# Splitting the pool mixer's tasks in two, interleaving the heads of the cross-attention, and moving the convolution's column fix to VectorE in a decoder block on eight cores

## The chip, the cores and the metric

One Trainium2 chip runs the kernel on its eight cores, one batch entry of 4096 tokens per core; the cores exchange nothing. A core has TensorE (PE in the profile, its weight loads PEld), VectorE (DVE), ScalarE (ACT), GpSimd (POOL) and SyncE (SP), each with its own in-order queue of instructions, and they wait for each other through semaphores. PE writes its results to PSUM, which has eight banks; everything else stands in SBUF. The metric is the device time of the slowest core in microseconds.

## The reference

One decoder block in three parts, each with a norm ahead of it and a residual sum behind it. The first part mixes a pooled half (running means over 2, 4, 8 and 16 tokens, then a 128x128 matrix per group) with a causal attention of 8 heads that selects 3 earlier blocks of 256 keys and the own one; the second is a cross-attention of 4 heads of 256 over 256 memory tokens, with normalised queries and keys; the third a feed-forward network with a causal convolution of three taps ahead of a gated product.

```python
# pool mixer, per group g of width w
outs.append((c - c_prev) / cnt[None, :, None] - uf[..., sl])
mixed = jnp.einsum('bsgc,gcd->bsgd', pooled, pool_w)
return mixed.reshape(B, S, POOL_WIDTH) * pool_scale
...
# cross-attention
q = (h @ w_xq).reshape(B, S, XATTN_HEADS, XATTN_HEAD_DIM)
q = _rms_norm(q, xq_norm_g)
s = jnp.einsum('bshd,bmhd->bhsm', q, k) * (XATTN_HEAD_DIM ** -0.5)
p = jax.nn.softmax(s, axis=-1)
return jnp.einsum('bhsm,bmhd->bshd', p, v).reshape(B, S, D_MODEL) @ w_xo
...
# feed-forward
up = conv(h @ w_up, conv_w) + conv_b
gate, val = up[..., :D_FF], up[..., D_FF:]
return (silu(gate) * val) @ w_down
```

## The kernel before

Each core walks over eight tiles of 512 tokens; features lie on the 128 partitions and tokens along the row. A class `Tracker` emits every instruction in program order and adds the semaphore waits that its operands need, so the order of the code is the order on each engine's queue, and all matmuls show as L197, all other operations as L193, DMA issues as L202. What tells operations apart in the profile are the tiles' names: `WR` the four slots of streamed weights, `HT` the normalised input, `XT` the residual, `SQR` squares for a norm, `PT` attention probabilities, `SCR` scratch in float32, `BFA` the bfloat16 region that holds in turn queries, `MIX`, `XQ`, `XO` and the feed-forward's products `ACTT`, `ps` a PSUM bank.

Weights come in pieces in a fixed list, four slots deep. `w_get` takes the next piece, and `w_flush` issues the load of a further one from POOL's queue as soon as PE has finished with the slot; POOL's elementwise operations stand in the same queue between these loads. Banks are handed out in rotation from named pools (line 407): `g` has banks 0 to 6, `n` bank 7, `x` 0 to 3, `y` 4 to 7, `bg` 3 and 5.

A tile goes through these stages:

1. Norm, key and query projections with rotation, value projection, block selection (lines 493 to 593).
2. Attention (lines 599 to 684). Its steps run over 8 heads and 4i+4 key chunks in tile i. Step n issues the scores of step n (a matmul `ps<-BFA,KT`, on the diagonal chunks a mask matmul as well), their exponential on ACT (`PT<-ps`) and, two steps behind, the product with the values (`ps<-PT,VA`). At a head's last value product DVE takes the reciprocal of the sums (1x512), and two steps later `fin` spreads it over 64 partitions with a matmul of one row (`ps<-SCR,ONE`), copies it and multiplies. At four of the steps, one fifth of the loop apart, `u_task(g)` (line 601) does one group of the pool mixer: a projection of 8 matmuls into bank 3, a copy of it to `UB` on ACT, on DVE g+1 additions of shifted rows and a scaled difference into `PL`, then the matmul `ps<-SCR,PW` of `PL` into bank 5 and its scaled copy to `MIX` on ACT.
3. Output projection and residual sum, with the sum of squares for the next norm (lines 690 to 698).
4. Cross-attention (lines 700 to 738). For each of the four heads: a query projection of 16 matmuls into two banks (`proj_fm`), then `rms_sum`: two squares on ACT, two matmuls with ones into a third bank, Ln and Exp on ACT, and two multiplications on DVE that read the two projection banks and write `XQ`. When all four are done, for each head: scores for two halves of the memory, two exponentials, a matmul pair with ones for the denominators, the reciprocal (128x512) on DVE, and two products with the values, each scaled by DVE into `XO`. Then the projection `xo`.
5. Feed-forward (lines 740 to 821). `up_pair(j)` projects 256 gate and 256 value features (32 matmuls into four `g` banks); `pre_chunk` takes the convolution's three taps, the third on ACT, two on DVE, and writes the first and last two columns to `ZZ`; ACT applies Silu, POOL multiplies into `ACTT`. The first two columns of each feature need the tile before: `fix_cols01` (line 772) computes them anew for several chunks at once, in 6 + 6 short operations on POOL, a Silu on ACT and a product into `ACTT`. It is called after pairs 0 to 5, after pairs 6 and 7, and after pairs 8 to 10. `down(0)` over the first 12 chunks stands behind the second call, `down(1)` over the other 10 behind the third.

## Time and profile before

| | |
|---|---|
| median of the 2 runs shown | 3974.74 us (3925.05 to 4024.44) |
| the profiled execution | 3950.86 us |
| its span, on the slowest core | 3949.8 us (the cores: 3875.1 to 3949.8) |
| PE busy | 2892.4 us, 73% |
| DVE busy | 1760.8 us, 45% |
| ACT busy | 1538.4 us, 39% |
| POOL busy | 720.8 us, 18% |
| chain that ended last | PE 52%, DVE 22%, DMA 8%, issue 8%, ACT 7%, POOL 2% |

The shares are averages over stages of different kinds. No engine is busy throughout, so the place to look is the idle time of PE inside each stage, and the operation that ended it.

### The profile page before, as it was taken

How to read it: one execution, taken by the hardware profiler on the slowest of the kernel's cores; microseconds unless marked ns; L12 is line 12 of the kernel's file. 1: busy time of each engine (PE TensorE's matmuls, PEld its weight loads, DVE VectorE, ACT ScalarE, POOL GpSimd, SP SyncE). 2: the span in 40 equal slices, each digit the busy share in tenths (PEclk: the TensorE clock that was granted, in tenths of full speed). 3: DMA queues.
4: the chain of work that ended last, by engine and by line, in shares of the span. 5: the costliest groups of instructions: out<-in, count | busy, mean ns of one | idle time of the engine just before them, and what ended most of it. 6: DMA issues, size and time to landing. Idle time of an engine off the chain costs nothing.

```text
span 3949.8 us, 42103 instructions; the slowest of 8 cores (3875.1 to 3949.8 us)
## 1 busy us (share of the span) xinstructions
PE 2892.4 (73%) x11120; PEld 1126.0 (29%) x11120; DVE 1760.8 (45%) x2715; ACT 1538.4 (39%) x3330; POOL 720.8 (18%) x974
## 2 busy tenths in 40 slices
PE   3668756786667757787677866778668789688788
PEld 1223322232322322232222322223222223222233
DVE  3645354454435453363534535236352255422353
ACT  2323233243433235342453425544256433266332
POOL 1003400052002400033000430003300014100033
PEclk9678876898778978888788988789877778677777
DMA  8336931497126960379303892037920259610379
GB/s 116 43 48 86 135 57 16 59 121 114 27 37 77 118 94 6 48 88 145 45 11 43 101 139 38 10 44 94 147 38 6 27 71 112 100 17 6 43 86 112
DMA packets 563252, 269.50 MB, mean 68 GB/s; under 512 B 190928, under 2 KB 544464, under 8 KB 562896
## 3 DMA queue, kind: packets, MB, share of 16 engines
q0 software_dynamic: 540960, 227.87, 49.7%
q1 hardware_dynamic: 22064, 38.95, 3.3%
q8 instruction: 100, 1.64, 0.2%
q14 instruction: 128, 1.05, 0.1%
HBM read 477.84 MB, written 16.78 MB: 125 GB/s over the span
## 4 chain that ended last, share of the span: by engine, by line
PE 52%; DVE 22%; DMA 8%; issue 8%; ACT 7%; POOL 2%; DVEq 1%; ACTq 0%; POOLq 0%; SPq 0%
PE ps L197 52%; DVE SCR L193 15%; DMA WR<-w_down 4%; ACT SCR L193 3%; ACT SQR L193 2%; DMA WR<-w_up 2%; DVE BFA L193 1%; DMA XT<-xT 1%; DMA yT<-OST 1%; DVE XT L193 1%; POOL SCR L193 1%; DVE KT L193 1%; ACT PT L193 1%; POOL BFA L193 1%; DVE BB L193 1%
## 5 line engine op out<-in xcount | busy, mean ns | idle before, releaser
L197 PE MATMUL ps<-HT,WR 128*128 128x512 bf16 (+1 forms) x4160 | 1086.6, 418 | 115.0 <-DVE HT L193 89.4
L197 PE MATMUL ps<-BFA,WR 128*128 128x512 bf16 x2432 | 664.7, 436 | 206.6 <-DMA WR<-w_down 80.0
L193 ACT ACTIVATE PT<-ps 128x512 bf16<-128x512 f32 x1216 | 627.5, 563 | 365.9 <-PE ps L197 357.3
L197 PEld LDWEIGHTS ps<-HT,WR 128*128 128x128 bf16 x4160 | 430.2, 104 | 743.7 <-issue 438.9
L193 DVE SCALAR_TENSOR_TENSOR SCR<-ps,VEC,SCR 128x510 f32<-128x510 f32 x704 | 511.8, 747 | 226.6 <-ACT ZZ L193 167.0
L193 DVE RECIPROCAL SCR<-ps 1x512 f32<-1x512 f32 (+1 forms) x96 | 322.2, 3356 | 511.1 <-PE ps L197 506.9
L197 PE MATMUL ps<-PT,VA 128*65 128x512 bf16 (+3 forms) x1152 | 517.8, 450 | 16.7 <-ACT PT L193 14.3
L197 PE MATMUL ps<-BFA,KT 80*128 80x512 bf16 (+3 forms) x1152 | 516.5, 457 | 4.1 <-ACT BFA L193 4.1
L197 PEld LDWEIGHTS ps<-BFA,WR 128*128 128x128 bf16 x2432 | 258.2, 108 | 600.8 <-issue 444.3
L193 ACT ACTIVATE SCR<-ps,VEC 128x512 f32<-128x512 f32 x352 | 273.7, 780 | 384.4 <-PE ps L197 383.9
L193 ACT ACTIVATE SQR<-XT 128x512 bf16<-128x512 f32 x192 | 119.4, 628 | 693.4 <-DVE XT L193 428.3
L193 DVE TENSOR_TENSOR XT<-ps,XT 128x512 f32<-128x512 f32 x192 | 132.6, 692 | 442.4 <-PE ps L197 442.3
L197 PE MATMUL ps<-SQR,CB 128*128 128x512 bf16 (+1 forms) x336 | 134.4, 405 | 220.0 <-ACT SQR L193 215.4
L193 ACT ACTIVATE SCR<-SCR 128x512 f32<-128x512 f32 (+3 forms) x325 | 194.1, 597 | 239.5 <-DVE SCR L193 129.4
L202 POOL DMA_DIRECT2D WR<-w_up x176 | 156.4, 889 | 672.1 <-PE ps L197 622.2
L193 POOL TENSOR_TENSOR BFA<-SCR 128x512 bf16<-128x512 f32 (+3 forms) x200 | 229.6, 1148 | 149.1 <-ACT ZZ L193 103.1
L197 PEld LDWEIGHTS ps<-PT,VA 128*65 128x65 bf16 x1152 | 152.6, 133 | 315.6 <-issue 298.3
L202 POOL DMA_DIRECT2D WR<-w_out x32 | 28.0, 874 | 1139.0 <-PE ps L197 1139.0
L197 PE MATMUL ps<-SCR,ONE 1*64 1x512 f32 x128 | 100.8, 880 | 146.1 <-DVE SCR L193 146.1
L193 DVE SCALAR_TENSOR_TENSOR HT<-XT,VEC,SCR 128x512 bf16<-128x512 f32 x192 | 129.4, 747 | 141.9 <-ACT SCR L193 141.9
L197 PEld LDWEIGHTS ps<-BFA,KT 80*128 80x128 bf16 x1152 | 132.1, 115 | 153.3 <-issue 144.1
L193 ACT ACTIVATE SQR<-ps 128x512 bf16<-128x512 f32 (+1 forms) x136 | 79.1, 582 | 238.1 <-PE ps L197 237.9
(73 smaller groups left out, 1872.4 us busy)
## 6 DMA issues: line engine op xcount, KB each, us to landing
WR<-w_up POOLq DMA_DIRECT2D x176, 512.0 KB, 7.5
WR<-w_in POOLq DMA_DIRECT2D x64, 512.0 KB, 8.2
WR<-w_down POOLq DMA_DIRECT2D x64, 384.0 KB, 8.5
WR<-w_down POOLq DMA_DIRECT2D x64, 320.0 KB, 7.7
XT<-xT SPq DMA_DIRECT2D x64, 256.0 KB, 7.7
WR<-w_out POOLq DMA_DIRECT2D x32, 512.0 KB, 5.8
WR<-w_xq POOLq DMA_DIRECT2D x32, 512.0 KB, 6.0
WR<-w_xo POOLq DMA_DIRECT2D x32, 512.0 KB, 5.8
```

Of the source, the lines that this page charges most:

```text
L193: return self._emit(eng, eng, 1, lambda: getattr(e, meth)(out, *args, **kw), reads, [out])
L197: return self._emit("pe", "pe", 1, lambda: e.matmul(out, lhsT, rhs, start=start, stop=stop), [lhsT, rhs], [out], inc=inc)
L202: return self._emit(q, semkey, 16, lambda: e.dma_start(out=out, in_=in_), [in_], [out], waiter=q)
```

## The change

Four edits:

- `u_task` ends with `PL`. A new `u_task2` does the matmul with `PW` and the copy to `MIX`, five steps of the attention loop later.
- The query projection of a cross-attention head is issued ahead of the norm of the head before it. The projections take their banks from pool `x`, the norm's sums from `y`.
- In the cross-attention the scores of a head are issued ahead of the denominators and products of the head before it, with scores in `x` and the rest in `y`.
- The thirteen short operations of `fix_cols01` other than its Silu go to DVE.

```diff
--- before.py
+++ after.py
@@ -624,6 +624,8 @@
             if i == 0:
                 tr.op("dve", "tensor_tensor", TMP16, src[:, 16:32], INVC[:, g * 16:(g + 1) * 16], op=ALU.mult)
                 tr.op("dve", "tensor_tensor", PL[:, 0:16], TMP16, UB[:, 16:32], op=ALU.subtract)
+
+        def u_task2(g):
             mb = bank("bg")
             tr.mm(mb[:, :], PW[:, g, :], PL, start=True, stop=True, inc=True)
             tr.op("act", "activation", MIX[:, g, :], mb[:, :], AF.Copy, scale=vcol(V_PSC + g))
@@ -635,11 +637,10 @@
         steps = [(h, kt) for h in range(8) for kt in range(nkt)]
         LA = 2
         deferred = []
-        bg_at = {(g + 1) * len(steps) // 5: g for g in range(4)}
-        if not T_BG:
-            bg_at = {}
-            for g in range(4):
-                u_task(g)
+        bg_at = {}
+        for g in range(4):
+            bg_at[(g + 1) * len(steps) // 5] = (u_task, g)
+            bg_at[(g + 1) * len(steps) // 5 + 5] = (u_task2, g)
 
         def qk(n):
             h, kt = steps[n]
@@ -679,7 +680,7 @@
             while deferred and deferred[0][0] <= n - LA:
                 deferred.pop(0)[1]()
             if n in bg_at:
-                u_task(bg_at[n])
+                bg_at[n][0](bg_at[n][1])
         while deferred:
             deferred.pop(0)[1]()
 
@@ -700,33 +701,52 @@
         if STOP_AFTER in ("B", "C"):
             nacc.finish(float(D), R_N)
             xnorm_apply(XT, V_GX, HT, T)
-            for hd in range(4):
-                wt = w_get(f"xq{hd}")
-                xs = proj_fm(wt, 2, hrhs, T)
-                rms_sum(xs, T, ONES, 256.0, R2s[hd % 2])
+            def finish_xq(hd, xs):
+                rms_sum(xs, T, ONES, 256.0, R2s[hd % 2], pool="y")
                 for dc in range(2):
                     tr.op("dve", "scalar_tensor_tensor", XQ[:, hd * 2 + dc, :], xs[dc], vcol(V_XQG + dc), R2s[hd % 2],
                           op0=ALU.mult, op1=ALU.mult)
+
+            prev = None
             for hd in range(4):
+                wt = w_get(f"xq{hd}")
+                xs = proj_fm(wt, 2, hrhs, T, pool="x")
+                if prev is not None:
+                    finish_xq(*prev)
+                prev = (hd, xs)
+            finish_xq(*prev)
+
+            def xsc(hd):
                 pslots = []
                 for mt in range(2):
-                    sb_ = bank()
+                    sb_ = bank("x")
                     for dc in range(2):
                         tr.mm(sb_[:, :], XK[:, hd * 2 + dc, mt * 128:(mt + 1) * 128], XQ[:, hd * 2 + dc, :],
                               start=(dc == 0), stop=(dc == 1), inc=(dc == 1))
                     slot = (hd * 2 + mt) % 4
                     tr.op("act", "activation", PT[:, slot, :], sb_[:, :], AF.Exp, scale=1.0 / 16.0)
                     pslots.append(slot)
-                db = bank()
+                return pslots
+
+            def xpv(hd, pslots):
+                db = bank("y")
                 for mt in range(2):
                     tr.mm(db[:, :], ONES, PT[:, pslots[mt], :], start=(mt == 0), stop=(mt == 1), inc=(mt == 1))
                 tr.op("dve", "reciprocal", RDEN, db[:, :])
                 for dch in range(2):
-                    ob = bank()
+                    ob = bank("y")
                     for mt in range(2):
                         tr.mm(ob[:, :], XV[:, mt, (hd * 2 + dch) * 128:(hd * 2 + dch + 1) * 128], PT[:, pslots[mt], :],
                               start=(mt == 0), stop=(mt == 1), inc=(mt == 1))
                     tr.op("dve", "tensor_tensor", XO[:, hd * 2 + dch, :], ob[:, :], RDEN, op=ALU.mult)
+
+            prev = None
+            for hd in range(4):
+                ps_ = xsc(hd)
+                if prev is not None:
+                    xpv(*prev)
+                prev = (hd, ps_)
+            xpv(*prev)
             nacc = RmsAcc(KC, T, ONES, "n") if STOP_AFTER == "C" else None
             for jj in range(4):
                 wt = w_get(f"xo{jj}")
@@ -776,15 +796,15 @@
                     lo, hi = base + c0, base + c1
                     pa = (FXA if base == 0 else FXB)[:, 0:n, :]
                     tmp = FXT[:, 0:n, :]
-                    tr.op("pool", "tensor_tensor", pa, ZR[:, lo:hi, 2:4], WB[2][:, lo:hi, :], op=ALU.mult)
-                    tr.op("pool", "tensor_tensor", tmp, ZR[:, lo:hi, 1:3], WB[1][:, lo:hi, :], op=ALU.mult)
-                    tr.op("pool", "tensor_tensor", pa, pa, tmp, op=ALU.add)
-                    tr.op("pool", "tensor_tensor", tmp, ZR[:, lo:hi, 0:2], WB[0][:, lo:hi, :], op=ALU.mult)
-                    tr.op("pool", "tensor_tensor", pa, pa, tmp, op=ALU.add)
-                    tr.op("pool", "tensor_tensor", pa, pa, WB[3][:, lo:hi, :], op=ALU.add)
+                    tr.op("dve", "tensor_tensor", pa, ZR[:, lo:hi, 2:4], WB[2][:, lo:hi, :], op=ALU.mult)
+                    tr.op("dve", "tensor_tensor", tmp, ZR[:, lo:hi, 1:3], WB[1][:, lo:hi, :], op=ALU.mult)
+                    tr.op("dve", "tensor_tensor", pa, pa, tmp, op=ALU.add)
+                    tr.op("dve", "tensor_tensor", tmp, ZR[:, lo:hi, 0:2], WB[0][:, lo:hi, :], op=ALU.mult)
+                    tr.op("dve", "tensor_tensor", pa, pa, tmp, op=ALU.add)
+                    tr.op("dve", "tensor_tensor", pa, pa, WB[3][:, lo:hi, :], op=ALU.add)
                     ps_.append(pa)
                 tr.op("act", "activation", ps_[0], ps_[0], AF.Silu)
-                tr.op("pool", "tensor_tensor", ACTT[:, slot0:slot0 + n, 0:2], ps_[0], ps_[1], op=ALU.mult)
+                tr.op("dve", "tensor_tensor", ACTT[:, slot0:slot0 + n, 0:2], ps_[0], ps_[1], op=ALU.mult)
 
             def down(hf, slots):
                 nk = len(slots)
```

Three places of the order on the engines, with the waits that the `Tracker` put there. First PE in the attention of tile 0, around the first pool-mixer group, before: `HT,WR` is the group's projection, `SCR,PW` its small matmul, `KT`, `CB` and `VA` the scores, the mask and the value product of the steps.

```order
L197 MATMUL ps7<-PT,VA 65x512 [waits s_act]
L197 MATMUL ps3<-HT,WR 128x512 [waits s_wr2]
L197 MATMUL ps3<-HT,WR 128x512 x7
L197 MATMUL ps5<-SCR,PW 128x512 [waits s_dve]
L197 MATMUL ps1<-BFA,KT 128x128
L197 MATMUL ps1<-CB 128x128
L197 MATMUL ps7<-PT,VA 65x384 [waits s_act]
L197 MATMUL ps4<-SCR,ONE32 64x512
```

The same place in the changed kernel:

```order
L197 MATMUL ps7<-PT,VA 65x512 [waits s_act]
L197 MATMUL ps3<-HT,WR 128x512 [waits s_wr2]
L197 MATMUL ps3<-HT,WR 128x512 x7
L197 MATMUL ps1<-BFA,KT 128x128
L197 MATMUL ps1<-CB 128x128
L197 MATMUL ps7<-PT,VA 65x384 [waits s_act]
L197 MATMUL ps4<-SCR,ONE32 64x512 [waits s_dve]
L197 MATMUL ps2<-BFA,KT 128x512
...
L197 MATMUL ps6<-PT,VA 65x384 [waits s_act]
L197 MATMUL ps4<-SCR,ONE32 64x512 [waits s_dve]
L197 MATMUL ps5<-SCR,PW 128x512
L197 MATMUL ps0<-BFA,KT 128x512
```

The small matmul moved behind fifteen matmuls of the attention's steps and two of the reciprocal's spread (`ONE32`).

Second, PE in the query projections of tile 0's cross-attention (`HT,WR` a projection, `SQR,CB` the sums of squares), before:

```order
L197 MATMUL ps2<-HT,WR 128x512 [waits s_wr1]
L197 MATMUL ps2<-HT,WR 128x512 x7
L197 MATMUL ps3<-HT,WR 128x512 x8
L197 MATMUL ps4<-SQR,CB 128x512 [waits s_act] x2
L197 MATMUL ps5<-HT,WR 128x512 [waits s_wr2]
L197 MATMUL ps5<-HT,WR 128x512 x7
L197 MATMUL ps6<-HT,WR 128x512 [waits s_dve]
L197 MATMUL ps6<-HT,WR 128x512 x7
L197 MATMUL ps0<-SQR,CB 128x512 [waits s_act,s_dve]
L197 MATMUL ps0<-SQR,CB 128x512 [waits s_act]
```

And in the changed kernel:

```order
L197 MATMUL ps3<-HT,WR 128x512 x8
L197 MATMUL ps4<-SQR,CB 128x512 [waits s_act] x2
L197 MATMUL ps0<-HT,WR 128x512 [waits s_dve,s_wr2]
L197 MATMUL ps0<-HT,WR 128x512 x7
L197 MATMUL ps1<-HT,WR 128x512 [waits s_dve]
L197 MATMUL ps1<-HT,WR 128x512 x7
L197 MATMUL ps5<-SQR,CB 128x512 [waits s_act] x2
L197 MATMUL ps2<-HT,WR 128x512 [waits s_dve,s_wr3]
L197 MATMUL ps2<-HT,WR 128x512 x7
L197 MATMUL ps3<-HT,WR 128x512 [waits s_dve]
L197 MATMUL ps3<-HT,WR 128x512 x7
L197 MATMUL ps6<-SQR,CB 128x512 [waits s_act] x2
```

The sums of a head moved behind the projection of the next head; the third and fourth projections write banks 0 to 3 again and wait for DVE there. Behind the rows shown stand two more sums and the first scores (`XK`), which wait for DVE as well.

Third, the first column fix of tile 0, on POOL before (`ZZ` and `WBT` hold the columns and the taps), with the weight loads that follow it:

```order
L193 TENSOR_TENSOR SCR<-SCR 128x24 [waits s_pool]
L193 TENSOR_TENSOR SCR<-ZZ,WBT 128x24 [waits s_pool]
L193 TENSOR_TENSOR SCR<-SCR 128x24 [waits s_pool]
L193 TENSOR_TENSOR SCR<-SCR,WBT 128x24 [waits s_pool]
L193 TENSOR_TENSOR BFA<-SCR 128x12x2 [waits s_act,s_pool]
L202 DMA WR<-w_down 128x12x128 [waits s_pe,s_wr0]
L202 DMA WR<-w_down 128x12x128 [waits s_wr1,s_pe]
```

In the changed kernel these stand on DVE, ahead of the next pair's taps (`ps..,VEC,SCR`), and the last waits for POOL's products:

```order
L193 TENSOR_TENSOR SCR<-SCR 128x24 [waits s_dve]
L193 TENSOR_TENSOR SCR<-ZZ,WBT 128x24 [waits s_dve]
L193 TENSOR_TENSOR SCR<-SCR 128x24 [waits s_dve]
L193 TENSOR_TENSOR SCR<-SCR,WBT 128x24 [waits s_dve]
L193 TENSOR_TENSOR BFA<-SCR 128x12x2 [waits s_act,s_dve,s_pool]
L193 SCALAR_TENSOR_TENSOR SCR<-ps3,VEC,SCR 128x510 [waits s_act,s_pe]
L193 SCALAR_TENSOR_TENSOR SCR<-ps3,VEC,SCR 128x510 [waits s_dve]
```

All thirteen left POOL's queue, where the loads of `w_down` now follow the products of the pair directly.

## Rows read from the trace of the kernel before

**Rows 1.** The page, its first line.

```profile
span 3949.8 us, 42103 instructions; the slowest of 8 cores (3875.1 to 3949.8 us)
```

**Rows 2.** Waits: who waited for whom, us in total, times, longest.

```profile
PE ps L197 <- POOL BFA L193: 77.4, 10, 9.2
```

**Rows 3.** Groups by form: names, shapes, count, busy us, mean ns, idle before.

```profile
L197 PE MATMUL ps<-SCR,PW 128*128 128x512 bf16 x32 | 16.9, 527 | 125.8 <-DVE SCR L193 125.8
L193 ACT ACTIVATE BFA<-ps,VEC 128x512 bf16<-128x512 f32 x32 | 22.0, 688 | 122.3 <-PE ps L197 122.3
```

**Rows 4.** Timeline, attention of tile 7: start us, us, engine, operation, [idle before].

```profile
3499.60 2.18 ACT L193 ACTIVATE PT<-ps 128x512 bf16<-128x512 f32 x4
3503.49 0.60 ACT L193 ACTIVATE SCR<-ps 128x512 f32<-128x512 f32 x1 [1.71 <-PE ps L197]
3505.99 0.58 PE L197 MATMUL ps<-SCR,PW 128*128 128x512 bf16 x1 [2.60 <-DVE SCR L193]
...
3507.26 0.59 ACT L193 ACTIVATE PT<-ps 128x512 bf16<-128x512 f32 x1
...
3509.67 4.43 ACT L193 ACTIVATE PT<-ps 128x512 bf16<-128x512 f32 x9 [0.21 <-PE ps L197]
...
3637.19 0.58 PE L197 MATMUL ps<-SCR,PW 128*128 128x512 bf16 x1 [5.06 <-DVE SCR L193]
```

**Rows 5.** Stretches: us, busy time of each engine, then PEclk, DMA share, GB/s.

```profile
2127.50:2130.50 3.00, 2.69 (x6) 0.52 (x5) 3.00 (x6) 0.00 (x0) 0.00 (x0) 0.50 0.19 25
...
150.00:236.00 86.00, 52.47 (x150) 18.11 (x150) 48.27 (x52) 18.81 (x42) 1.75 (x2) 0.56 0.10 13
```

**Rows 6.** Timeline, cross-attention queries of tile 0.

```profile
262.68 0.38 PE L197 MATMUL ps<-HT,WR 128*128 128x512 bf16 x1 [2.58 <-DVE HT L193]
...
271.60 0.38 PE L197 MATMUL ps<-SQR,CB 128*128 128x512 bf16 x1 [0.62 <-ACT SQR L193]
271.81 3.62 PE L197 MATMUL ps<-HT,WR 128*128 128x512 bf16 x16
...
272.85 0.63 ACT L193 ACTIVATE SCR<-SCR 128x512 f32<-128x512 f32 x1
273.65 1.41 DVE L193 SCALAR_TENSOR_TENSOR BFA<-ps,VEC,SCR 128x512 bf16<-128x512 f32 x2 [6.48 <-ACT SCR L193]
...
276.27 0.38 PE L197 MATMUL ps<-SQR,CB 128*128 128x512 bf16 x1 [0.62 <-ACT SQR L193]
```

**Rows 7.** Timeline, cross-attention of tile 0.

```profile
285.93 1.02 PE L197 MATMUL ps<-BFA,XK 128*128 128x512 bf16 x4
...
289.25 3.36 DVE L193 RECIPROCAL SCR<-ps 128x512 f32<-128x512 f32 x1
...
307.82 1.29 DVE L193 TENSOR_TENSOR BFA<-ps,SCR 128x512 bf16<-128x512 f32 x2 [0.24 <-DVE SCR L193]
```

**Rows 8.** Timeline, feed-forward of tile 0, around the first two column fixes.

```profile
395.00 2.09 POOL L202 DMA_DIRECT2D WR<-w_down  x2 [0.32 <-issue]
...
402.14 12.21 PE L197 MATMUL ps<-BFA,WR 128*128 128x512 bf16 x48 [2.87 <-DMA WR<-w_down]
...
411.91 4.10 POOL L202 DMA_DIRECT2D WR<-w_down  x4 [0.35 <-PE ps L197]
...
417.95 13.33 PE L197 MATMUL ps<-BFA,WR 128*128 128x512 bf16 x48 [3.60 <-DMA WR<-w_down]
```

**Rows 9.** Timeline, feed-forward of tile 0, around the third column fix.

```profile
451.69 4.62 DVE L193 SCALAR_TENSOR_TENSOR SCR<-ps,VEC,SCR 128x510 f32<-128x510 f32 x6 [0.58 <-ACT ZZ L193]
...
456.46 1.26 POOL L193 TENSOR_TENSOR BFA<-SCR 128x512 bf16<-128x512 f32 x1 [1.43 <-DVE SCR L193]
...
461.81 9.30 PE L197 MATMUL ps<-BFA,WR 128*128 128x512 bf16 x36 [8.70 <-POOL BFA L193]
```

**Rows 10.** Timeline, two short dependent DVE operations, attention of tile 0.

```profile
160.44 0.17 DVE L193 TENSOR_TENSOR SCR<-SCR,INVC 128x16 f32<-128x16 f32 x1
160.72 0.17 DVE L193 TENSOR_TENSOR SCR<-SCR 128x16 bf16<-128x16 f32 x1
```

## Prediction

> **What bounds the kernel now.** I read the page's head first: the span is 3949.8 us [rows 1], and the profiled execution took 3950.86 us. The sum below is made against that; it lies 0.6% under the median of the runs shown (3974.74, from 3925.05 to 4024.44), inside their spread. PE is busy for 73%, so the question is which waits of PE the edits touch. The list of waits and the groups by form give the first two. PE waits 125.8 us ahead of the 32 small matmuls with `PW`, always for DVE, and ACT waits 122.3 us ahead of the copies behind them [rows 3]. For bank or product of POOL's `BFA`, PE waits 77.4 us in ten places, up to 9.2 [rows 2]. The third look is at the cross-attention's timeline: there PE's waits are short, 0.62 per wait for a square [rows 6], and the heads' second half is DVE's: four times 3.36 + 1.29 = 18.6 of the 19.9 us from the first reciprocal (289.25) to the last product (309.11) [rows 7].
>
> **Attention, the split task.** In tile 7 the stream of exponentials ends at 3499.60 + 2.18 = 3501.78, ACT copies the projection until 3504.09, and then nothing runs but the pooling on DVE: PE waits 2.60 and starts `PW` at 3505.99; the exponentials resume at 3507.26 [rows 4]. The first three are (3509.67 - 3507.26) / 3 = 0.80 apart, against 2.18 / 4 = 0.545 in the stream ahead, so 0.77 more is lost on the slow start; the sixth begins at 3509.67 + 2 x 0.49 = 3510.65. After the change ACT goes on at 3504.1, does five exponentials until 3506.8, then the copy of 0.69 [rows 3], and the sixth begins at 3507.5 to 3507.6: 3.05 earlier. To be on time `PW` has to start at 3506.2; `PL` is there at 3505.85. For the later tasks of a tile each additional doubling of the window adds (5.06 - 2.60) / 3 = 0.82 [rows 4], so `PL` is 0.5, 1.3 and 2.1 late. The whole waits would give 3.05, 3.87, 4.69, 5.51; less the lateness, and less the slow start again for half of it and all of it in the last two: 3.1 + 3.4 + 3.0 + 2.7 = 12.2 per tile, 61 over tiles 3 to 7. Tiles 1 and 2 I take at the slow pace of 0.80, so that five steps hide 4.0: of 2.6 + 3.4 + 4.2 + 5.1 = 15.3 us, 1.3 stay, and about 1.2 is lost where `PW` lands ahead of a reciprocal's spread, 13 each, 26. In tile 0 DVE has 48.27 of 86 us to do [rows 5] and sets the pace of heads of four steps; I give it 1.5 per task, 6. Together **-93**. From below, without the slow starts, 10.3 x 5 + 22 + 4 = 78; from above the whole 125.8. The cover is the exponentials of five steps; without it the wait is back, only elsewhere.
>
> **Cross-attention, the queries.** What is removed: heads follow each other by 276.27 - 271.60 = 4.67, of which 18 matmuls at (3.62 - 0.38) / 15 = 0.216 take 3.87 [rows 6], so 0.8 per head, 3.2 per tile. What is added: pool `x` has four banks, and a projection takes two. The third projection therefore writes the banks of the first, which are free only when the gains of the first have read them, and the sums that these gains need now stand right ahead of it on PE. That chain (sum, Ln, Exp, gain) is in the trace: the last sum starts at 271.60, the next projection at 271.81, and the gain of the first bank ends at 273.65 + 1.41 / 2 = 274.35 [rows 6]. With 0.2 for the signal the projection would start 2.74 late. Before, it had other banks and waited for none of this. The same kind of chain at the stage's head cost 2.58 [rows 6]. I take 2.65, twice per tile (third and fourth projection). All later work on PE is queued behind. The squares of the last head stand on ACT behind Ln and Exp of the head before, and its sums keep the first scores back, by the same chain again: 2.95. Net 2 x 2.65 + 2.95 - 3.2 = +5.05 per tile.
>
> **Cross-attention, scores and products.** Since DVE fills this stage, running PE ahead saves only gaps on DVE: of 19.9 - 18.6 = 1.3 us I give 0.4 [rows 7]. Against it the first reciprocal, now 289.25 - 285.93 = 3.32 behind the first scores [rows 7], stands behind the second head's scores, whose banks wait for the gains of the last head: 1.2. So +0.8, and 5.85 x 8 = 47 with the queries. Then the clock. Behind a wait of this kind the matmuls ran at a granted clock of 0.50, the lower of the two levels (1.2 GHz), in tile 4 [rows 5]. A projection's half of eight matmuls at twice 0.21 loses 1.7; two projections in eight tiles give 27. I take 23: **+70**, with 47 for no such loss and 47 + 54 = 101 for both halves.
>
> **The column fix.** Its cost on POOL is seen at the third fix: POOL's product ends at 456.46 + 1.26 = 457.72, PE restarts at 461.81, 4.1 later [rows 9]. The first two stand in the same queue ahead of the loads of `w_down` [rows 8]; without them the loads go out 4.1 earlier. PE's wait of 2.87 before the first chunk goes, and of the 3.60 at 417.95 about 1.4, since the loads issued at 411.91 also need PE to be done with the slots: 4.3. Bounds are 2.9 (the second wait stays) and 5.5 (all but one issue of 4.10 / 4 = 1.0). On DVE two short dependent operations are 160.72 - 160.44 = 0.28 apart [rows 10], so 12 take 3.3. DVE's taps end at 456.31 [rows 9], the fix would end at 459.6 and PE start at 459.9, 1.9 earlier; if DVE got going only when POOL's product is over, at 457.72, the gain is 0.6. I take 1.3 as the middle. 5.6 x 8 = **-45**, bounds 28 and 59. What hides the first two on DVE is its slack in the up projection: eight taps of 4.62 / 6 = 0.77 [rows 9], 6.2 per pair of 32 x 0.2135 = 6.8 us, and seven banks.
>
> The Trainium skill, page "SBUF — State Buffer", section "Who interferes with whom", says that a VectorE instruction with two SBUF inputs contends with a GpSimd instruction that reads SBUF, the second being blocked until the first is done. No row of before shows the fix on DVE beside POOL's product, so the trace can't say. By that rule the third fix gives 0.6 and not 1.3, and the sum is 5.6 us higher, 3888; it speaks against this edit.
>
> **Sum.** 3951 - 93 + 70 - 45 = 3883. With all bounds at their good end 3951 - 126 + 47 - 59 = 3813, at their bad end 3951 - 78 + 101 - 28 = 3946.
>
> **Rivals.** (a) The interleaving does what it looks like: PE never waits in the queries, the 3.2 go and 1.4 more behind the reciprocals [rows 6, 7]. Then -4.6 x 8 = -37 stands for +70: 3951 - 93 - 37 - 45 = 3776. For it speaks that the squares are off PE's path; against it the bank rotation, plain in the order. 0.07. (b) The clock stays down longer behind the new waits than eight matmuls: 3883 + 31 to 3946. For it: PE is at 0.56 over the 86 us of tile 0's attention, with many short waits [rows 5]. 0.13. (c) The fix on DVE is held until POOL's products are over, at all three places, and the loads gain only the 2.9: 3900. 0.10. For it speaks that POOL's product and the fix meet at all three places; against it that each is over within 1.26 [rows 9]. It is the rival that the rule of "SBUF — State Buffer" in the Trainium skill describes. (d) The other side: DVE becomes the bound in the feed-forward. The place is the pair behind each of the first two fixes: 6.2 us of taps per pair leave 0.6 us of slack, so 3.3 more are worked off over five pairs; if DVE already lags by three banks (about 5 us), PE stands for the 3.3 instead. Then 2 x 3.3 x 8 = +53 in place of -45: 3951 - 93 + 70 + 53 = 3981, slower than before. Against it: at 451.69 DVE had waited 0.58 for ACT [rows 9], so it does not lag there. 0.06. (e) Attention and feed-forward give all they hold: 3951 - 126 + 70 - 59 = 3836. 0.09.
>
> **The numbers.** The forecast has 0.55, with 3845 to 3915 as its own range. A range of 3820 to 3940 takes in (c), (e) and most of (b) and leaves out (a), (d) and the end of (b), under 2 in 10. Some 2% is what a measurement of this kernel can tell from no change, and 2% under 3951 is 3872: all of (a) and (e) and some 0.24 of the forecast's 0.55 lie under it, 0.40. Slower takes (d)'s upper half and cases that I don't see, 0.05. Within 2%: 0.55.
>
> **What would show it.** Right: the wait ahead of `PW` falls from 125.8 to some 25, and ACT's ahead of the copies with it; in the queries two new waits of 2.6 per tile ahead of a projection, ended by DVE's gains, with 0.50 granted behind them; the first reciprocal 4.5 behind the first scores; no fix on POOL, loads of `w_down` 4 us earlier, and the wait for `w_down` down by 4 per tile. Wrong: no wait ahead of the third projection (a), or PE waiting for DVE's taps behind a fix (d), or the waits ahead of `PW` only moved to the next reciprocal's spread.

## The result, and the profile after

The changed kernel takes 3828.72 us in the median of 11 runs (3819.68 to 4003.54), the kernel before beside it 3931.47 (3924.35 to 4024.44). The ratio is 0.9727, with a 95% interval of 0.9701 to 0.9753: 2.7% faster, some 103 to 107 us. The forecast was 3883, 68 below its base of 3951. The sign is right, the size is not, and the time lies inside the range of 3820 to 3940. In the executions left out of the comparisons, the cores of one die ran at a lower granted clock; all times below are of executions without that, unless it is said.

The page's first line after, then the spans and granted clocks of the chip's two dies (cores 0 to 3 and cores 4 to 7), after and before:

```profile
span 3818.7 us, 41999 instructions; the slowest of 8 cores (3774.5 to 3818.7 us)
```

```profile
die 0 (median of its cores): 3804.1 us, clock 0.851
die 1 (median of its cores): 3794.2 us, clock 0.850
```

```profile
die 0 (median of its cores): 3907.2 us, clock 0.839
die 1 (median of its cores): 3935.2 us, clock 0.814
```

The span of 3949.8 [rows 1] on which the forecast was built is that of a core of die 1. Its granted clock was 0.025 below die 0's; in the stretch from 3200 to 3700 us it was 0.74, against 0.84 on die 0. So 3951 is 20 above the median of the runs that the change was measured against (3931), and those 20 have nothing to do with the change. Parts are therefore compared below on cores without that stretch (die 0 of before, all eight of after).

The two waits that the change was to remove, after (groups by form: names, shapes, count, busy us, mean ns, idle before and what ended it):

```profile
L197 PE MATMUL ps<-SCR,PW 128*128 128x512 bf16 x32 | 13.9, 434 | 31.7 <-DVE SCR L193 31.6
L193 ACT ACTIVATE BFA<-ps,VEC 128x512 bf16<-128x512 f32 x32 | 22.0, 687 | 48.4 <-PE ps L197 48.2
L197 PE MATMUL ps<-HT,WR 128*128 128x512 bf16 x4096 | 1058.3, 414 | 149.5 <-DVE HT L193 73.5 <-DVE BFA L193 41.7 <-DMA WR<-w_up 13.8
```

PE's wait ahead of `PW` fell from 125.8 to 31.7 and ACT's ahead of the copies from 122.3 to 48.4 [rows 3]. The third row holds what came instead: 41.7 us in which PE stands ahead of a projection until DVE's gains (`DVE BFA`) free a bank. In the attention of tile 7, ACT's queue after, which answers [rows 4]:

```profile
3412.46 0.60 ACT L193 ACTIVATE SCR<-ps 128x512 f32<-128x512 f32 x1 [1.36 <-PE ps L197]
3412.95 2.57 ACT L193 ACTIVATE PT<-ps 128x512 bf16<-128x512 f32 x5
3415.43 0.69 ACT L193 ACTIVATE BFA<-ps,VEC 128x512 bf16<-128x512 f32 x1
3416.02 3.20 ACT L193 ACTIVATE PT<-ps 128x512 bf16<-128x512 f32 x7
```

Five exponentials stand where ACT was idle, and the sixth begins 3416.02 - 3413.06 = 2.96 behind the end of the first copy; before it was 3510.65 - 3504.09 = 6.56. The queries of tile 0's cross-attention on PE, which answer [rows 6]:

```profile
259.49 0.59 PE L197 MATMUL ps<-SQR,CB 128*128 128x512 bf16 x2
262.66 5.21 PE L197 MATMUL ps<-HT,WR 128*128 128x512 bf16 x16 [2.58 <-DVE BFA L193]
267.71 0.59 PE L197 MATMUL ps<-SQR,CB 128*128 128x512 bf16 x2
270.81 3.61 PE L197 MATMUL ps<-HT,WR 128*128 128x512 bf16 x16 [2.50 <-DVE BFA L193]
274.26 0.59 PE L197 MATMUL ps<-SQR,CB 128*128 128x512 bf16 x2
276.99 0.86 PE L197 MATMUL ps<-SQR,CB 128*128 128x512 bf16 x2 [2.13 <-ACT SQR L193]
277.69 1.02 PE L197 MATMUL ps<-BFA,XK 128*128 128x512 bf16 x4
```

The third and fourth projection wait 2.58 and 2.50, and the last sum 2.13 for its squares. Behind the first wait the 16 matmuls take 5.21, behind the second 3.61.

The first column fix, on POOL's queue, where the product of the pair ahead of it stands before the loads of `w_down`. First before (core 5, where the first load goes out at 395.00 [rows 8]), then after:

```profile
389.18 1.26 POOL L193 TENSOR_TENSOR BFA<-SCR 128x512 bf16<-128x512 f32 x1 [1.42 <-DVE SCR L193]
```

```profile
382.44 1.27 POOL L193 TENSOR_TENSOR BFA<-SCR 128x512 bf16<-128x512 f32 x1 [1.35 <-DVE SCR L193]
383.64 1.07 POOL L202 DMA_DIRECT2D WR<-w_down  x1
```

Before, the load went out 4.6 us behind the end of that product (390.44), and now it goes out directly behind it, as forecast.

Summed over the eight tiles from the traces' rows, mean per core:

| us | before | after | forecast |
|---|---|---|---|
| attention | 1173 | 1071 (-102) | -93 |
| cross-attention: queries | 186 | 240 (+54) | +63 |
| cross-attention: scores, products, projection `xo` | 397 | 393 (-5) | +6 |
| feed-forward | 1231 | 1181 (-50) | -45 |
| all else | 838 | 837 (-1) | 0 |

### The profile page after: what moved, and what is told of

It is laid out like the page before. It is cut to its first block, busy times and chain, and to the rows that moved or that the text cites. A ratio compares the mean times of both kernels' runs of the same rounds, so it can differ in the third digit from the quotient of the medians.

```text
span 3818.7 us, 41999 instructions; the slowest of 8 cores (3774.5 to 3818.7 us)
## 1 busy us (share of the span) xinstructions
PE 2784.4 (73%) x11120; PEld 1099.8 (29%) x11120; DVE 1828.8 (48%) x3027; ACT 1514.9 (40%) x3330; POOL 656.4 (17%) x662
## 4 chain that ended last, share of the span: by engine, by line
PE 49%; DVE 24%; DMA 10%; issue 8%; ACT 7%; DVEq 1%; POOL 1%; ACTq 0%; SPq 0%; POOLq 0%
PE ps L197 49%; DVE SCR L193 17%; DMA WR<-w_down 4%; ACT SCR L193 4%; DMA WR<-w_up 3%; DVE BFA L193 2%; ACT SQR L193 1%; DMA XT<-xT 1%; DVE XT L193 1%; DMA yT<-OST 1%; DVE KT L193 1%; ACT PT L193 1%; DVE BB L193 1%; DVEq L161 1%; DVE KM L193 1%
## 5 line engine op out<-in xcount | busy, mean ns | idle before, releaser
L197 PE MATMUL ps<-HT,WR 128*128 128x512 bf16 (+1 forms) x4160 | 1068.9, 412 | 165.7 <-DVE HT L193 89.6
L197 PE MATMUL ps<-BFA,WR 128*128 128x512 bf16 x2432 | 630.7, 419 | 189.1 <-DMA WR<-w_down 102.9
L193 ACT ACTIVATE PT<-ps 128x512 bf16<-128x512 f32 x1216 | 614.3, 563 | 316.7 <-PE ps L197 308.3
L197 PE MATMUL ps<-PT,VA 128*65 128x512 bf16 (+3 forms) x1152 | 484.4, 421 | 34.5 <-ACT PT L193 26.0
L197 PE MATMUL ps<-BFA,KT 80*128 80x512 bf16 (+3 forms) x1152 | 483.8, 428 | 4.1 <-ACT BFA L193 4.1
L197 PE MATMUL ps<-SQR,CB 128*128 128x512 bf16 (+1 forms) x336 | 125.0, 388 | 207.0 <-ACT SQR L193 200.5
L193 POOL TENSOR_TENSOR BFA<-SCR 128x512 bf16<-128x512 f32 x176 | 224.3, 1274 | 174.5 <-ACT ZZ L193 126.0
L197 PEld LDWEIGHTS ps<-PT,VA 128*65 128x65 bf16 x1152 | 144.7, 126 | 324.5 <-issue 299.2
L193 ACT ACTIVATE SCR<-ps,EPSV 128x512 f32<-128x512 f32 (+1 forms) x125 | 84.9, 680 | 177.7 <-PE ps L197 127.7
```

Of the source, the lines that this page charges most:

```text
L193: return self._emit(eng, eng, 1, lambda: getattr(e, meth)(out, *args, **kw), reads, [out])
L197: return self._emit("pe", "pe", 1, lambda: e.matmul(out, lhsT, rhs, start=start, stop=stop), [lhsT, rhs], [out], inc=inc)
```

## Experiments

**Each part alone.** Three kernels take one edit each on the kernel before; the fourth takes the cross-attention back out of the changed kernel.

```
e1_split:   before + u_task and u_task2, five steps apart
e2_cross:   before + interleaved queries and scores, pools x and y
e3_fix:     before + tr.op("dve", ...) in fix_cols01
e4_nocross: after  - interleaved queries and scores
```

> The kernel before with the pool mixer's small matmul and copy moved five steps later, and nothing else. Theory, from the two traces: the attention becomes about 101 us shorter (1173 to 1072 on die 0), so about 3930 - 101 = 3829, and the wait ahead of PW is near 32 instead of 126. Rival, the forecast's term: -93, so 3837. Second rival, that part of the attention's gain in the changed kernel came from the other edits (weights or clock that reach the attention in another state): less than 80, above 3850.

Measured in e1_split: the attention 1068 us (-105), the other parts within 10 us of before (cross-attention 579 instead of 583, feed-forward 1241 instead of 1231); fastest run 3819.64, against 3943.94 of the kernel before on the same chip.

> The kernel before with both halves of the cross-attention interleaved and with the pools of four banks, and nothing else. Theory, from the traces: queries +54, scores and products with the projection behind them -5, together +49, so about 3979, slower than before by 1.2%. Rival, the forecast's term with its loss by the clock: +70, about 4000. Rival of the other sign, that interleaving fills PE: -37, about 3893.

Measured in e2_cross: queries 239, the rest of the stage 392, together +47; fastest run 3986.87. Interleaving costs time by itself, and the rival of the other sign is out.

> The kernel before with the column fix on DVE, and nothing else. Theory: -46 (the forecast had -45), about 3884, of which 33 in the stretch from the up projection to the end of the first down projection and 12 in the second down projection. Rival, contention of the fix with POOL's products: -28 or less, above 3902. Rival, DVE becomes the bound: above 3930.

Measured in e3_fix: the feed-forward 1201 us, against 1241 and 1248 in the two kernels above, which have the old fix and ran on the same chip. That is -40 to -47. The fastest run, 3911.01, lies above the 3902 that was set as the mark of the rival, and only 33 below the 3943.94 of the kernel before on this chip; the attention, which this edit does not touch, took 1180 us here and 1173 in the kernel before. So the verdict rests on the feed-forward's own time and not on the total.

> The changed kernel with the cross-attention of before: the split and the fix remain. Theory, if the parts add up: 3828 - 49 = 3779. With the forecast's +70 for the interleaving: 3758. If the interleaving does fill PE: 3828 + 37 = 3865.

Measured in e4_nocross: attention 1068, queries 186, rest of the stage 395, feed-forward 1203; fastest run 3783.27. The parts add up, and the kernel without the interleaving is the faster one.

**Where the cross-attention loses.** Two kernels interleave only one half of it:

```
e5_queries: after, with the scores and products of before
e6_scores:  after, with the queries of before
```

> The changed kernel with only the queries interleaved; scores and products as before. Theory: the whole loss of the cross-attention is in the queries, by the two waits for a bank in each tile. So the queries keep 240 us (186 in the kernel before), scores, products and the projection behind them go back to 397 from 392, and the time is 3828 + 5 = 3833. Rival: the interleaved scores also cost, as the forecast had it (+6); then 3822.

Measured in e5_queries, in one execution (3845.01 us): queries 244, rest of the stage 391 (expected 397). The loss is in the queries. The -5 of the table's third row is no effect of the interleaved scores: without them the rest is 391, and the kernels with the cross-attention of before range from 393 to 398 (e1_split, e4_nocross, before, e3_fix).

> The changed kernel with only the scores and products interleaved; the queries as before. Theory: queries 186, scores, products and projection 392 instead of 397, since the slow stretch of PE falls into the time in which DVE sets the pace; 3828 - 54 = 3774. If the interleaved scores wait for banks of the last queries only because the queries use the same four banks, the first reciprocal comes 3.3 and not 4.5 behind the first scores, and it is 8 to 10 us less still, 3765. Rival, the loss is in the scores: above 3800.

Measured in e6_scores: queries 195 instead of 186, rest of the stage 396; ratio to before 0.9699 (0.9629 to 0.9769), fastest run 3808.54. The expected gain of 5 did not come. The total lies above the rival's mark of 3800, but the whole stage is only 8 us longer than in the kernel before (591 instead of 583), all of it in the queries. The first reciprocal came anywhere from 2.4 to 5.0 behind the first scores. A likely reason is that the last queries still hold banks 0 to 3, and other ones of them in each tile; no run separates that.

**Is it the banks?** The interleaved queries again, with six banks to go round (projections in `q`, sums in `z`; the base is e5_queries); then, in e8_squares, also with the squares right behind the projection (the last two lines), in place of those in `rms_sum`. Lines are shortened at the dots.

```diff
-    ppools = {... "bg": [3, 5]}
+    ppools = {... "bg": [3, 5], "q": [0, 1, 2, 3, 4, 5], "z": [6, 7]}
...
-                xs = proj_fm(wt, 2, hrhs, T, pool="x")
+                xs = proj_fm(wt, 2, hrhs, T, pool="q")
+                for c in range(2):
+                    tr.op("act", "activation", PT[:, 2 * (hd % 2) + c, :], xs[c], AF.Square)
```

> As the run with only the queries interleaved, but the projections take their banks from six instead of four (0 to 5) and the sums from the other two. Theory: it is the shortage of banks that costs. Both waits ended by DVE's gains ahead of a projection go (42 us), and the slow matmuls behind them (15), only the 2.1 ahead of the last sum stays: queries 180 to 186 instead of 240, 3833 - 55 = 3778. Rival, the sums stand in the way as such (PE waits for the chain in any bank): queries stay above 220.

Measured in e7_sixbanks (mean of die 1): queries 188, the rest of the stage 392. PE in tile 1:

```profile
680.01 3.62 PE L197 MATMUL ps<-HT,WR 128*128 128x512 bf16 x16
683.46 0.59 PE L197 MATMUL ps<-SQR,CB 128*128 128x512 bf16 x2
683.89 3.62 PE L197 MATMUL ps<-HT,WR 128*128 128x512 bf16 x16
687.35 0.59 PE L197 MATMUL ps<-SQR,CB 128*128 128x512 bf16 x2
690.13 0.86 PE L197 MATMUL ps<-SQR,CB 128*128 128x512 bf16 x2 [2.19 <-ACT SQR L193]
```

No projection waits any more. It was the shortage of banks; the order by itself gains nothing against 186 as long as the last sum waits 2.2.

> As the run with six banks, and the squares of a head are taken right behind its projection, into the four slots of the probabilities, so that they don't stand behind Ln and Exp of the head before on ACT. Theory: of the 2.1 ahead of the last sum some 1.2 stay (two squares of 0.6), none of the other squares' waits; queries 170 to 175, about 8 to 10 us less than with six banks alone, 3768 to 3770. Rival: DVE or ACT needs the slots earlier, no change against six banks.

Measured in e8_squares: queries 176, ratio to before 0.9561 (0.9517 to 0.9605). The wait for squares is gone from the list, and the queries take 10 us less than in the plain order. No run has the early squares without the six banks.

**The clock.** Three kernels fill a wait of PE with matmuls whose result is never read. First ahead of the third and fourth projection of the changed kernel:

```diff
+                if hd >= 2:
+                    wb = bank("n")
+                    for _ in range(12):
+                        tr.mm(wb[:, :], ONES, HT[:, 0, :], start=True, stop=True, inc=False)
                 xs = proj_fm(wt, 2, hrhs, T, pool="x")
```

> The changed kernel, with 12 matmuls more (as above, never read) ahead of the third and of the fourth projection of each tile, where PE waits 2.6 us for a bank. They fill the wait, not more (12 x 0.2135 = 2.56), and change no output. Theory: of the 54 us that the queries lost, 15 are matmuls at the lower clock behind the wait, where the forecast had 23. The queries fall from 240 to about 226. Rival: as much as the forecast said, to 217. Second rival, no clock loss in the queries: 240 or more.

Measured in e13_warmq: the queries 225, as expected. But the rest of the stage went from 393 to 405, and 3 of the 15 us remain. Where they went, in PE's rows of tile 1:

```profile
695.00 3.61 PE L197 MATMUL ps<-HT,WR 128*128 128x512 bf16 x16
...
707.73 0.92 PE L197 MATMUL ps<-SQR,CB 128*128 128x512 bf16 x2 [2.14 <-ACT SQR L193]
708.44 1.91 PE L197 MATMUL ps<-BFA,XK 128*128 128x512 bf16 x4
...
728.76 2.63 PE L197 MATMUL ps<-BFA,WR 128*128 128x512 bf16 x6
732.98 4.60 PE L197 MATMUL ps<-BFA,WR 128*128 128x512 bf16 x10 [1.59 <-DVE BFA L193]
```

The third and the fourth projection run at full pace. The slow stretch now begins behind the wait of 2.14, behind which the changed kernel still ran at full pace: the four score matmuls take 1.91 instead of 1.02, and the ten of `xo` 4.60 instead of 2.1. The loss moved on to the next waits.

Then ahead of `xo` in the kernel without interleaving (e4_nocross), first 24 of them at the head of the projection, then 17 behind its first six matmuls.

> The changed kernel with the cross-attention of before, and 24 matmuls more per tile (ones times HT into the norm's bank, never read) ahead of the projection behind the cross-attention, so that PE has work where it waited 1.5 and 3.5 us for the last products. They change no output. Theory: the kernel before loses 19 us behind these waits to matmuls at the granted clock of 0.50, and that is what the interleaved scores got back (the projection's stage went from 255 to 226 us). With PE busy the clock stays: the stage falls by 15 to 18 us from 252, the wait itself stays. Rival: the slow stretch has nothing to do with the wait; the stage stays within 3 us of 252 or grows by the 24 matmuls (5 us per tile, 41).

The only execution of this kernel (e9_warm) is one of those left out of the comparisons, so it decides nothing. The 17 matmuls, in e14_warm6:

```diff
+            def xo_rhs(k):
+                if k == 6 and not wdone:
+                    wdone.append(1)
+                    wb = PSB[7]
+                    for _ in range(17):
+                        tr.mm(wb[:, :], ONES, HT[:, 0, :], start=True, stop=True, inc=False)
+                return XO[:, k, :]
```

> The changed kernel with the cross-attention of before, where the first six matmuls of the projection behind it go first, then 17 that are never read (ones times HT, 3.6 us, no output changed) fill PE's wait of 3.5 for the last products, then the rest. Theory: the kernel before lost 10 x 0.21 = 2.1 us per tile to the lower clock behind this wait, and the new order of the cross-attention got that back by having its slow stretch elsewhere. Without the idle time the stage goes from 252.7 to about 236 us. Rival, seen where the waits of the queries were filled: the slow stretch only comes later, at the next waits, and the stage and the up projection together stay within 5 us of 757.

Measured in e14_warm6: the stage of `xo` 234 instead of 253, the feed-forward 1206 against 1203. PE in tile 1 without (e4_nocross) and with the filling:

```profile
719.42 2.54 PE L197 MATMUL ps<-BFA,WR 128*128 128x512 bf16 x6 [0.27 <-DVE BFA L193]
724.49 4.59 PE L197 MATMUL ps<-BFA,WR 128*128 128x512 bf16 x10 [2.52 <-DVE BFA L193]
```

```profile
714.50 1.46 PE L197 MATMUL ps<-BFA,WR 128*128 128x512 bf16 x6 [0.34 <-DVE BFA L193]
715.79 3.83 PE L197 MATMUL ps<-HT,CB 128*128 128x512 bf16 x17
719.46 0.38 PE L197 MATMUL ps<-BFA,WR 128*128 128x512 bf16 x1
720.01 2.10 PE L197 MATMUL ps<-BFA,WR 128*128 128x512 bf16 x9 [0.18 <-DVE BFA L193]
```

Here the loss is gone, and at most 3 us of it come back in the feed-forward. Behind this wait the kernel with the cross-attention of before lost 18 / 8 = 2.3 us per tile in the mean.

**The column fix and POOL.** The last product ahead of each fix goes to DVE:

```diff
-                    tr.op("pool", "tensor_tensor", ACTT[:, slot0 + cc, :], ag, av, op=ALU.mult)
+                    tr.op("dve" if cc == 1 and j in (5, 7, 10) else "pool", "tensor_tensor", ACTT[:, slot0 + cc, :], ag, av, op=ALU.mult)
```

> The changed kernel with the last product ahead of each column fix on DVE instead of POOL. Theory: the one short operation of each fix that takes 1.17 us is blocked by POOL's product of 1.26, which starts just ahead of it. Without that product on POOL no operation of the fix takes over 0.4 (24 of 312 in the changed kernel), and PE's wait for the third fix is 0.3 shorter or the same, since the product costs DVE 0.7. Rival: the long operation has another cause and stays.

Measured in e16_dveprod: none of the 312 short operations takes over 0.4, where 24 took 1.16 to 1.23 on a core of the changed kernel. The third fix is 3.04 long instead of 4.05, the wait behind it 7.09 instead of 7.22. The cause is shown; the product's 0.69 on DVE eats the gain.

**Put together.** One kernel takes split, fix, six banks, early squares, 24 filling matmuls ahead of `xo`, and a distance of nine steps instead of five for the small matmul (five in tile 0); the next also takes the fix's two chains in turn; the last has 17 filling matmuls instead of 24.

```diff
-            bg_at[(g + 1) * len(steps) // 5 + 5] = (u_task2, g)
+            bg_at[(g + 1) * len(steps) // 5 + (5 if i == 0 else 9)] = (u_task2, g)
```

> Split and fix of the changed kernel, the small matmul nine instead of five steps later (five in the first tile), queries interleaved over six banks with early squares, old order of scores, and the 24 matmuls ahead of the projection. Theory: the wait ahead of PW falls from 32 to about 8 us and the attention by 20 more, queries 176, projection stage 235; against the run with early squares (3766 to 3770) -20 - 16 = about 3732. Rival: the longer distance only moves the wait to the reciprocal's spread, and the attention stays at 1064 or more: 3752.

Measured in e11_all: ratio to before 0.9468 (0.9421 to 0.9516). Attention 1034 us (1063 in e8_squares) and a wait ahead of `PW` of 2.6, a gain of 29 where 20 were expected; queries 177. The 16 us expected of the filling matmuls did not come: the rest of the cross-attention took 388 us, against 390 in e8_squares.

> The run before, with the column fix's two chains of six operations each taken in turn instead of one behind the other (a second small scratch for it). Theory: two dependent short operations start 0.28 apart, two independent ones 0.12, so 12 take about 1.9 instead of 3.3; PE's wait for the third fix falls by 1.3 per tile, 10 us, to about 3722. The one operation that stands against POOL's product keeps its 1.0. Rival: the gain drowns, since POOL's product then ends last; below 4 us.

Measured in e12_fix2: ratio 0.9445 (0.9394 to 0.9496), fastest run 3717.29. DVE in the third fix of tile 0, core 5, its last six operations ahead of the product:

```profile
440.14 0.28 DVE L193 TENSOR_TENSOR SCR<-ZZ,WBT 128x12 f32<-128x12 f32 x2
440.42 0.28 DVE L193 TENSOR_TENSOR SCR<-SCR 128x12 f32<-128x12 f32 x2
440.70 0.28 DVE L193 TENSOR_TENSOR SCR<-SCR,WBT 128x12 f32<-128x12 f32 x2
```

Two operations start within the 0.28 that one took. The expected 0.12 for independent operations was half of a row's 0.24 for two of them; in the changed kernel's trace such a pair starts 0.08 apart, and the chains taken in turn came to 0.14. The third fix is 3.11 long instead of 4.00 and the wait behind it 6.29 instead of 7.20: 7 us over the tiles, less than the 10 expected. The totals of the two kernels can't be told apart.

> The fastest kernel so far (3717 in its fastest run) with the 24 unread matmuls ahead of the projection replaced by 17 behind its first six, as in the run before this. Theory: 24 matmuls had pushed those six behind the wait, 6 x 0.2135 = 1.3 us per tile, which comes back: about 10 us less, 3708 to 3712. Rival: no difference.

Measured in e15_best: the cross-attention behind the queries 381 instead of 386 (die 1 of both kernels), half of the 10 expected, but the fastest run is 3724.23, against 3937.10 of before on its chip. No gain in the total.

## Why the prediction was wrong

The forecast lies 54 us above the time. 20 of them are its base, the profiled 3951 where the runs have 3931; 21 to 22 are the cross-attention, 9 the attention, 5 the feed-forward. The prediction gave 0.55 to a change within 2% and 0.40 to a faster kernel; the measured 2.7%, with its whole interval beyond 2%, is the second. The cross-attention alone decides between the two: with the 49 that it measured in place of 70, the prediction's own sum is 3951 - 93 + 49 - 45 = 3862, 2.3% below its base.

**The step that failed: "Then the clock ... I take 23", in the term of +70 for the cross-attention.** The waits were right almost to the tenth: 2.65 twice was 2.58 and 2.50, the first reciprocal was to begin 3.32 + 1.2 = 4.52 behind the first scores and began 4.45 to 4.53 behind, and DVE's chain was to save 0.4 and saved 0.4. That part was forecast as +47, and the whole term measured +49 (between 45 and 51, by which trace with the old cross-attention it is held against), so the clock cost the stage some 2 us by this sum and not 23. Two things were wrong. In the queries it cost 15 (e13_warmq), since behind the second wait the projection ran at full pace, in 58 of the 64 tiles on the eight cores. And the step put at nothing that the kernel before already paid for the lower clock in the same stage, in `xo`. Its rows in tile 1, core 2, and those of after:

```profile
742.87 1.46 PE L197 MATMUL ps<-BFA,WR 128*128 128x512 bf16 x6 [0.38 <-DVE BFA L193]
747.82 4.60 PE L197 MATMUL ps<-BFA,WR 128*128 128x512 bf16 x10 [3.50 <-DVE BFA L193]
```

```profile
730.41 2.72 PE L197 MATMUL ps<-BFA,WR 128*128 128x512 bf16 x6
734.66 0.38 PE L197 MATMUL ps<-BFA,WR 128*128 128x512 bf16 x1 [1.54 <-DVE BFA L193]
735.26 2.10 PE L197 MATMUL ps<-BFA,WR 128*128 128x512 bf16 x9 [0.22 <-DVE BFA L193]
```

Before, the six matmuls that need nothing of the last head run fast and idle time follows, and the ten on the path run slow. After, the six run slow, where PE has to wait for DVE anyway, and the ten fast. In the matmuls' own pace the queries lost 15 us and `xo` got 9 back, a net 6 (the rest of the difference to 2 lies in the waits); over the whole stage the granted clock stood at 0.50 for 135 us before and 147 after. What `xo` loses by its pace is 17 to 22 us in the kernels with the plain queries (before, e1_split, e3_fix, e4_nocross, e6_scores) and 13 to 14 in those whose queries wait twice per tile (after, e2_cross, e5_queries): in these traces the gain goes with the queries and not with the interleaved scores. That this low clock is a true loss in a kernel with the old cross-attention is shown by e14_warm6 (-18 us); that it moves on when one wait is filled and the next is left, by e13_warmq.

**Attention.** The forecast's mechanism holds; its size was short by 9 us (e1_split: by 12). Tile 0 gained 10 where 6 were given, and tile 7 some 19 on the cores compared, more than its four waits of 15.3 together. The price of the slow start was counted as 0.77 per wait. The granted clock in tile 7's attention rose from 0.82 to 0.88, as these stretches show, before on core 2 and after (us, busy time of PE, PEld, DVE, ACT and POOL, then PEclk):

```profile
3465.00:3673.00 208.00, 169.61 (x592) 55.71 (x598) 47.05 (x45) 135.81 (x265) 1.75 (x2) 0.82 0.04 6
```

```profile
3376.00:3566.00 190.00, 160.62 (x598) 52.95 (x598) 47.05 (x44) 134.26 (x266) 1.75 (x2) 0.88 0.05 6
```

PE is busy 9 us less with the same matmuls. Over all tiles PE's wait ahead of `PW` fell by 95 us, but its waits ahead of the value products rose from 17 to 35 and those ahead of the reciprocal's spread from 145 to 155, so that all waits together fell by 68; the other 34 of the 102 are busy time of PE. So some 27 of the 95 moved to other waits, the spread among them, which the prediction gave as a sign of being wrong, and the faster matmuls made up for it. That they are faster because idle time is gone is a reading of these rows; no run separates it.

**The fix.** 4.3 per tile from the earlier loads was 34.4 / 8 = 4.3, in the stretch from the up projection to the end of the first down projection; 1.3 for the third fix was 1.5 by PE's wait (8.7 to 7.2). The parts of the 4.3 came out otherwise than forecast: PE's wait ahead of the first chunk went from 2.7 to 0.1 per tile, those ahead of the later chunks fell by 0.5 where 1.4 were given, and about 1.0 came from the pace of the first down projection's matmuls. The wait that the list puts down to `w_down` fell by 1 per tile (93 to 85 us in all, mean of the cores) and not by the 4 that the prediction gave as a sign. At the third fix, the two ends between which the forecast took the middle are both wrong in their mechanism, so that its nearness is luck. DVE starts at once, and one operation of the twelve is held:

```profile
448.36 0.24 DVE L193 TENSOR_TENSOR SCR<-ZZ,WBT 128x12 f32<-128x12 f32 x2
448.71 1.17 DVE L193 TENSOR_TENSOR SCR<-SCR 128x12 f32<-128x12 f32 x1
449.98 0.17 DVE L193 TENSOR_TENSOR SCR<-ZZ,WBT 128x12 f32<-128x12 f32 x1
```

```profile
448.59 1.26 POOL L193 TENSOR_TENSOR BFA<-SCR 128x512 bf16<-128x512 f32 x1 [1.36 <-DVE SCR L193]
```

```profile
452.52 1.01 PE L197 MATMUL ps<-BFA,WR 128*128 128x512 bf16 x2 [7.21 <-DVE BFA L193]
```

The operation of 1.17 ends at 449.88, POOL's product at 449.85; the others take 0.16 to 0.19. So it is in all three fixes of all eight tiles, and not without the product (e16_dveprod). The Trainium skill, page "SBUF — State Buffer", section "Who interferes with whom", says that a VectorE instruction with two SBUF inputs and a GpSimd instruction that reads SBUF contend, and that whichever was issued first holds the other up until it is done. These rows agree: POOL's product starts 0.12 ahead of the operation that is held. The hold cost 1.0 per fix, not the whole head start.

**The rivals.** (a), that interleaving fills PE, is out by e2_cross and e5_queries; a gain in the queries appears only with six banks and early squares, and it is 10 us, not 37. (b), a longer low clock, is out: the queries lost 15 us by it and not more than the 23 taken. (c) is true for one operation per fix and not for the fix. (d), DVE as the bound, did not show: the feed-forward gained what was forecast. (e) comes nearest to the time with its 3836, but by luck: the attention gave 102 of its 126 and the feed-forward 50 of its 59, and the cross-attention cost 49 and not the 70 that it counts with.

## What to carry to other kernels

Software pipelining moves a consumer behind the next producer, so count the banks first: with two banks per producer and four in the pool, the third producer waits for the chain that was just moved ahead of it, while six banks had no such wait. When a new wait is priced with a loss by the clock, look whether the stage pays that loss already behind another wait (here some 2.3 us per tile in `xo`); it may only move, to a place where it costs less. Sum each part on cores with the same granted clock, and make the base of the sum the median of the runs, not the one profiled execution.

## What the runs showed of the hardware

- Filling one wait of PE with unread matmuls in each tile brought 18 us where the next waits were of 1.35 us (e14_warm6, tile 1). Filling two brought only 3 where waits of 2.14 and later 1.59 us followed (e13_warmq, tile 1); there the low clock began behind the first of them.
- A short DVE operation (8 to 24 columns, both inputs in SBUF) took 1.16 to 1.23 us when POOL's product of 1.26 ran beside it and 0.16 to 0.19 otherwise, in 24 fixes of 24 (changed kernel, core 3); without that product none did (e16_dveprod).
- Short DVE operations of two chains in turn start 0.14 apart in the mean (e12_fix2), those of one chain 0.28. Taking two chains in turn shortened a fix of twelve by 0.9 us.
